# Gate and output of a linear attention layer with tokens on partitions, and one DMA transpose per block of 256 tokens

### What does this kernel compute?

```python
def gla_mixer(h, w_in, w_gate2, b_gate, head_norm, w_out):
    ...
    q, k, v, z, glr = jnp.split(proj, [...], axis=-1)
    ...
    def step(S, inp):
        ...
        att = jnp.where(mask, jnp.einsum('bhtd,bhsd->bhts', qe, ke), 0.0)
        o = jnp.einsum('bhts,bhse->bhte', att, vb) + jnp.einsum('bhtd,bhde->bhte', qe, S)
        ...
    o = o * lax.rsqrt(jnp.mean(o * o, axis=-1, keepdims=True) + EPS)   # per-head RMSNorm
    o = o.reshape(B, L, D_INNER) * head_norm.astype(jnp.float32)
    y = o.astype(h.dtype) * jax.nn.silu(z)
    return y @ w_out
```

### Which lines change?

In every block of a GLA unit but the first, z and the output are computed with tokens on partitions, in matmuls of 512 columns. The sum of the head norm then runs along a row: ScalarE squares with an accumulated sum, and makes the factor of one number per token. GpSimd multiplies the gate by the head norm's gain (`scale_sg`, with the gain as a row in `hrow`), VectorE multiplies output, factor and gate into `yT`, and one DMA transpose, issued by SyncE, brings the block's 256 tokens (128 in the last block) to the channel layout that `outp` reads. The matmul with ones, the adds of GpSimd before it and `scale_y` remain for a unit's first block only. `yt`, `rs` and `os` shrink; `mask` moves ahead of `gate_sz(t, 0)`.

```diff
+def by_token(t):
+    return is_gla(t) and T[t][2] > 0
+def parts(t):
+    return 1 if by_token(t) and T[t][2] == NB - 1 else 2
...
+    def turned(t, c):
+        if parts(t) == 1:
+            return yT[:, 0:512].rearrange("p (k m) -> p k m", k=4)
+        return yT[:, :].rearrange("p (k c m) -> p k c m", k=4, c=2)[:, :, c, :]
...
+    def normed_late(t):
+        return is_gla(t) and not by_token(t)
... (z)
+            if by_token(t):
+                Wz = Wt[s][2][:, :].rearrange("p (kc n) -> p kc n", kc=8)
+                for c, (o, m) in enumerate(CHUNKS[b]):
...
+                    for kc in range(8):
+                        ins = h.matmul(PS[c][:, :], lhsT=hnT[:, kc, c0 + o:c0 + o + m], rhs=Wz[:, kc, :], start=kc == 0, stop=kc == 7)
+                    ins.then_inc(*z_full.up((t, c)))
+                return
... (outp)
+            if by_token(t):
+                for landed in outputs_in(t):
+                    h.wait_ge(*landed)
... (core)
+            if by_token(t):
+                h.matmul(PS[5][:, :], lhsT=am[par][:, o:o + m], rhs=vb[gc % 3][:, :], start=True, stop=False)
+                for dc in range(2):
+                    ins = h.matmul(PS[5][:, :], lhsT=qe[par][:, dc, o:o + m], rhs=Sb[(gc + 1) % 2][dc][:, :], start=False, stop=dc == 1)
...
-                if is_gla(t - 1) and not rows_late(t):
+                if normed_late(t - 1):
                     rows(t - 1)
... (square_out, ScalarE)
+                h.activation(out=turned(t, c), in_=PS[5][:, :].rearrange("p (k m) -> p k m", k=4), func=AF.Square, accum_out=ssq[:, c:c + 1]).then_inc(*o2_done.up((t, c)))
...
+                h.activation(out=rt[:, c:c + 1], in_=ssq[:, c:c + 1], func=AF.Ln, scale=1.0 / 512, bias=epsc[:, 0:1]).then_inc(*rt_step.up((t, c, 0)))
+                h.wait_ge(*rt_step.at((t, c, 0)))
+                h.activation(out=rt[:, c:c + 1], in_=rt[:, c:c + 1], func=AF.Exp, scale=-0.5).then_inc(*rt_step.up((t, c, 1)))
... (gate_sz, VectorE)
+                h.tensor_tensor(out=s, in0=PS[k][:, :], in1=s, op=ALU.mult).then_inc(*sz_gated.up((t, k)))
... (gate_out, VectorE)
+                h.wait_ge(*rt_step.at((t, c, 1)))
+                h.wait_ge(*sg_scaled.at((t, c)))
+                h.scalar_tensor_tensor(out=turned(t, c), in0=PS[5][:, :].rearrange("p (k m) -> p k m", k=4), scalar=rt[:, c:c + 1],
+                                       in1=zt[c][:, :].rearrange("p (k m) -> p k m", k=4),
+                                       op0=ALU.mult, op1=ALU.mult).then_inc(*yt_done.up((t, c)))
...
-                gate_sz(t, 0)
                 mask(t)
+                gate_sz(t, 0)
... (GpSimd)
+        def scale_sg(t, k):
...
+            h.tensor_tensor(out=zt[k][:, :], in0=s, in1=hrow[:, :], op=ALU.mult).then_inc(*sg_scaled.up((t, k)))
...
-            if is_gla(t - 1):
+            if normed_late(t - 1):
                 scale_y(t - 1)
             load_weights(t)
... (SyncE)
+            if by_token(t):
+                h.wait_ge(*out_full.at((t - 3, 3)))
+                if parts(t) == 2:
+                    h.wait_ge(*yt_done.at((t, 1)))
+                    h.dma_start_transpose(out=Y[t % 3][:, :, :].rearrange("p k (c m) -> p (k c) m", c=2),
+                                          in_=yT[:, :]).then_inc(*y_in[t % 2].up(t, 16))
+                else:
+                    h.wait_ge(*yt_done.at((t, 0)))
+                    h.dma_start_transpose(out=Y[t % 3][:, :, 0:128], in_=yT[:, 0:512]).then_inc(*y_in[t % 2].up(t, 16))
```

More of the change, by code:

```diff
@@ L150, in program @@
     cst = dt("cst", [128, 512])
+    hrowp = dt("hrowp", [8, 128, 512])
     out = nc.dram_tensor("out", [128, 8 * SEQ], F32, kind="ExternalOutput").ap()
@@ L177, in program @@
     Y = [sb("Y%d" % i, [128, 4, 256], BF16) for i in range(3)]
+    hrow = sb("hrow", [128, 512], F32)
     arena = sb("arena", [128, ARENA // 4], F32)
@@ L194, in program @@
     SB = over("SB", 28032, F32, [128, 4, 272])
[L195 to L200, removed]
+    yt = over("yt", 23680, F32, [128, 4, 144])
+    yT = over("yT", 23680, BF16, [128, 1024])
+    o2 = over("o2", 25984, BF16, [128, 4, 128])
+    o2s = over("o2s", 27008, F32, [128, 2, 128])
+    rs = over("rs", 28032, F32, [128, 144])
+    os_ = over("os", 28608, BF16, [128, 144])
+    am = [over("am%d" % i, 28896 + 512 * i, BF16, [128, 256]) for i in range(2)]
+    zt = [over("zt%d" % i, 29920 + 1024 * i, BF16, [128, 512]) for i in range(2)]
+    ssq = over("ssq", 31968, F32, [128, 2])
+    rt = over("rt", 32000, F32, [128, 2])
     PS = [E(nc.psum_tensor("ps%d" % i, [128, 512], F32)) for i in range(8)]
@@ L226, in program @@
     kd_in = [[[signal("kd_in%d%d%d" % (p, dc, i)) for i in range(2)] for dc in range(2)] for p in range(2)]
+    y_in = [signal("y_in%d" % p) for p in range(2)]
+    hrow_in, sg_scaled, rt_step = [signal(k) for k in ("hrow_in", "sg_scaled", "rt_step")]
     sums_end, sql_end = signal("sums_end"), signal("sql_end")
@@ L267, in kd_waits, with gate_used, outputs_in @@
         return kd_in[t % 2][dc][c if b == 0 else 0].at(t)
+    def gate_used(t, k):
+        if is_pool(t):
+            return y_gated.at((t, k))
+        u = t if k < parts(t) else t - 1
+        return sg_scaled.at((u, k)) if by_token(u) else sz_gated.at((u, 2 * k + 1))
+    def turned(t, c):
+        if parts(t) == 1:
+            return yT[:, 0:512].rearrange("p (k m) -> p k m", k=4)
+        return yT[:, :].rearrange("p (k c m) -> p k c m", k=4, c=2)[:, :, c, :]
+    def outputs_in(t):
+        return [y_in[t % 2].at(t)]
     GW = {"q": 0, "k": 1}
@@ L278, in out_bank @@
         return ((6, 2, 7, 4) if summed(now) or scaled(now) else (6, 7, 2, 4))[gg]
-    def rows_late(t):
-        return T[t][2] == 0
+    def normed_late(t):
+        return is_gla(t) and not by_token(t)
     def stat_bank(lb):
@@ L302, in z @@
             pool = li % 2 == 0
+            if by_token(t):
+                Wz = Wt[s][2][:, :].rearrange("p (kc n) -> p kc n", kc=8)
+                for c, (o, m) in enumerate(CHUNKS[b]):
+                    if g == 0:
+                        h.wait_ge(*hn_done.at((li, b, 7)))
+                    bank(c, (sz_gated, (t, c)))
+                    for kc in range(8):
+                        ins = h.matmul(PS[c][:, :], lhsT=hnT[:, kc, c0 + o:c0 + o + m], rhs=Wz[:, kc, :], start=kc == 0, stop=kc == 7)
+                    ins.then_inc(*z_full.up((t, c)))
+                return
             for k in halves:
@@ L344, in outp @@
                     h.wait_ge(*w_in[s][2 if li % 2 == 0 else 3][q].at((ui, "o")))
-            h.wait_ge(*(f_step.at((t, "y")) if li % 2 == 0 else y_scaled.at(t)))
+            if by_token(t):
+                for landed in outputs_in(t):
+                    h.wait_ge(*landed)
+            else:
+                h.wait_ge(*(f_step.at((t, "y")) if li % 2 == 0 else y_scaled.at(t)))
             for gg in range(4):
@@ L473, in core @@
             bank(5, (yt_done, (t, c)))
+            if by_token(t):
+                h.matmul(PS[5][:, :], lhsT=am[par][:, o:o + m], rhs=vb[gc % 3][:, :], start=True, stop=False)
+                for dc in range(2):
+                    ins = h.matmul(PS[5][:, :], lhsT=qe[par][:, dc, o:o + m], rhs=Sb[(gc + 1) % 2][dc][:, :], start=False, stop=dc == 1)
+                ins.then_inc(*core_full.up((t, c)))
+                return
             po = PS[5][:, 0:4 * m].rearrange("p (f m) -> p f m", f=4)
@@ L516, in pe @@
                 z(t, (1,))
-                if is_gla(t - 1):
-                    rows(t - 1)
                 u(t)
@@ L534, in pe @@
                 v(t, 0)
-                if is_gla(t - 1) and rows_late(t):
-                    rows(t - 1)
                 if len(CHUNKS[T[t][2]]) > 1:
@@ L574, in sig_a @@
         def sig_a(t, k):
-            n = BLOCKS[T[t][2]][1]
+            if k >= parts(t):
+                return
+            n = 256 if by_token(t) else BLOCKS[T[t][2]][1]
             h.wait_ge(*z_full.at((t, k)))
             if t > 0:
-                h.wait_ge(*(y_gated.at((t - 1, k)) if is_pool(t - 1) else sz_gated.at((t - 1, 2 * k + 1))))
+                h.wait_ge(*gate_used(t - 1, k))
             h.activation(out=sg[k][:, :, 0:n], in_=iview(k, n), func=AF.Exp, scale=-1.0).then_inc(*sig_step.up((t, k, 0)))
         def sig_b(t, k):
-            s = sg[k][:, :, 0:BLOCKS[T[t][2]][1]]
+            if k >= parts(t):
+                return
+            s = sg[k][:, :, 0:256 if by_token(t) else BLOCKS[T[t][2]][1]]
             h.wait_ge(*sig_step.at((t, k, 0)))
@@ L695, in square_out @@
             m = CHUNKS[T[t][2]][c][1]
+            h.wait_ge(*core_full.at((t, c)))
+            if by_token(t):
+                if normed_late(t - 1):
+                    h.wait_ge(*y_scaled.at(t - 1))
+                else:
+                    h.wait_ge(*y_in[(t - 1) % 2].at(t - 1))
+                h.activation(out=turned(t, c), in_=PS[5][:, :].rearrange("p (k m) -> p k m", k=4), func=AF.Square, accum_out=ssq[:, c:c + 1]).then_inc(*o2_done.up((t, c)))
```

(56 more changed lines are left out.)

### What did one profiled run look like?

The page is one execution under the profiler, slowest core; times in us unless marked ns, Lnnn a source line. Parts: engine busy times, 40 slices in busy tenths (PEclk is TensorE's granted clock), DMA queues, the critical chain, the costliest instruction groups (busy, mean ns, idle before and its releaser), DMA issues.

```text
span 1979.6 us, 53345 instructions; the slowest of 8 cores (1972.8 to 1979.6 us)
## 1 busy us (share of the span) xinstructions
PE 1876.3 (95%) x17762; PEld 1527.7 (77%) x17762; DVE 1312.7 (66%) x2263; ACT 1255.1 (63%) x2488; POOL 1004.0 (51%) x1142
## 2 busy tenths in 40 slices
PE   6799999979999999999989999998999999999994
PEld 4688888867777777777778988887777777777773
DVE  4665566787766666666765656657766666666776
ACT  4555455667666666667865455466776766666784
POOL 3448965775333333326573798557333233333454
PEclk8899999999999999999999999999999999999997
DMA  9422222321222213213131223232122122221012
GB/s 189 97 39 44 39 44 34 54 39 23 46 43 42 41 30 51 40 23 47 23 50 27 48 33 55 30 58 44 27 43 45 26 47 42 43 42 28 10 63 118
DMA packets 77848, 92.42 MB, mean 47 GB/s; under 512 B 42256, under 2 KB 44688, under 8 KB 75792
## 3 DMA queue, kind: packets, MB, share of 16 engines
q0 software_dynamic: 36576, 65.75, 21.4%
q1 hardware_dynamic: 41008, 23.25, 4.5%
HBM read 135.83 MB, written 8.39 MB: 73 GB/s over the span
## 4 chain that ended last, share of the span: by engine, by line
PE 84%; ACT 4%; DVE 4%; issue 3%; POOL 3%; DMA 1%; ACTq 0%; DVEq 0%; POOLq 0%
PE ps L352 21%; PE ps L315 20%; PE ps L419 11%; PE ps L332 10%; PE ps L439 10%; PE ps L461 3%; PE ps L368 3%; PE ps L479 3%; PE ps L476 1%; DMA W<-wpack 1%; DVE hnT L868 1%; PE ps L400 1%; PE ps L448 1%; POOL sqA L1095 1%; POOL SB L1157 1%
## 5 line engine op out<-in xcount | busy, mean ns | idle before, releaser
L352 PE MATMUL ps<-Y,W 128*128 128x256 bf16 (+2 forms) x4608 | 480.3, 263 | 22.0 <-POOL Y L1163 8.0
L315 PE MATMUL ps<-hnT,W 128*128 128x256 bf16 (+2 forms) x4608 | 482.3, 263 | 6.1 <-DVE Y L828 4.4
L352 PEld LDWEIGHTS ps<-Y,W 128*128 128x128 bf16 x4608 | 412.1, 99 | 66.6 <-issue 24.2
L315 PEld LDWEIGHTS ps<-hnT,W 128*128 128x128 bf16 x4608 | 414.4, 99 | 60.2 <-issue 10.2
L857 DVE TENSOR_TENSOR h<-h,ps 128x512 f32<-128x512 f32 (+2 forms) x576 | 342.0, 625 | 97.7 <-PE ps L352 91.5
L689 ACT ACTIVATE Sb<-S,el 128x512 bf16<-128x512 f32 x256 | 174.0, 718 | 226.8 <-DVE S L957 221.4
L1163 POOL TENSOR_TENSOR Y<-yt,rs 128x1024 bf16<-128x1024 f32 (+2 forms) x72 | 152.9, 2124 | 286.1 <-ACT rs L712 286.1
L419 PE MATMUL ps<-hnT,W 128*128 128x256 bf16 (+2 forms) x2304 | 252.8, 264 | 0.0
L1179 POOL TENSOR_TENSOR o2s<-o 128x256 f32<-128x256 bf16 (+1 forms) x132 | 86.5, 655 | 318.9 <-ACT o L700 318.5
L419 PEld LDWEIGHTS ps<-hnT,W 128*128 128x128 bf16 x2304 | 209.1, 99 | 44.6 <-issue 1.6
L332 PE MATMUL ps<-hnT,W 128*128 128x256 bf16 (+2 forms) x2304 | 239.4, 262 | 2.9 <-DVE hnT L868 2.3
(11 more groups left out here) (97 smaller groups left out, 2566.7 us busy)
## 6 DMA issues: line engine op xcount, KB each, us to landing
W<-wpack POOLq DMA_DIRECT2D x240, 256.0 KB, 4.9
out<-h SPq DMA_DIRECT2D x7, 1024.0 KB, 3.9
h<-x SPq DMA_DIRECT2D x5, 1024.0 KB, 10.7
kd<-ke SPq DMA_TRANSPOSE x144, 3.4
h<-x POOLq DMA_DIRECT2D x2, 1024.0 KB, 18.9
out<-h SPq DMA_DIRECT2D x2, 512.0 KB, 3.7
h<-x SPq DMA_DIRECT2D x1, 576.0 KB, 6.3
h<-x SPq DMA_DIRECT2D x1, 512.0 KB, 7.2
```

The lines of the kernel that those rows point to most:

```text
L315: ins = h.matmul(pz[:, f, :], lhsT=w, rhs=hnT[:, kc, c0:c0 + n], start=kc == 0, stop=kc == 7)
L352: ins = h.matmul(po[:, f, :], lhsT=Wo[:, kc, (2 * gg + f) * 128:(2 * gg + f + 1) * 128], rhs=Y[t % 3][:, kc, lo:n], start=kc == 0, stop=kc ...
```

### How fast was the old version?

| | |
|---|---|
| median of 3 runs | 1980.38 us (1980.32 to 1980.43) |
| the profiled execution's own time | 1981.44 us |
| its span on the slowest core | 1979.6 us |
| TensorE matmul busy | 1876.3 us (95%) |
| VectorE / ScalarE / GpSimd busy | 1312.7 / 1255.1 / 1004.0 us |
| chain of work that ended last | PE 84%; ACT 4%; DVE 4%; issue 3%; POOL 3%; DMA 1% |
| gate and v-like matmuls, L315 (z) and L439 (v) busy | 482.3 us in 4608 and 232.8 us in 1024 instructions |

### What did the forecast say?

The prediction took TensorE, busy 95% of the span, as the bound: 1980.4 - 8.4 - 2 - 9.7 + 8 + 2 = 1970, put at 1968 us for earlier weight loads. Range 1950 to 1988 us.

### Did it help?

Slower: a run takes 3.0% more time than it did.

The changed kernel takes 2040.0 us (median) against 1980.4 us: a ratio of 1.0296, 95% interval 1.0276 to 1.0316. It is 60 us slower where 12 us less were forecast.

The account below looks back on a forecast made before the run.

Parts of the forecast that it names:

- TensorE bounds the kernel: Whole kernel: TensorE is busy for 95% of the span, running from z to the output projection with no wait that matters.
- The two small steps cost perhaps 0.5 us: ScalarE's two small steps take perhaps 0.5 us of the 8.5 us between gated output ready and projection start.
- z and the row matmul save 0.15 us per block: TensorE, 56 full blocks: z gains about 0.04 us and the dropped matmul with ones 0.11 us, 8.4 us in all.
- the rest 2 us: TensorE: the last blocks and the wider output matmuls together save 2 us.
- the 9.7 us wait: The wait for the sums of GpSimd, 9.7 us in 7 places, goes.
- The large transpose takes 5 us: Output transpose, four times a key transpose's bytes: estimated to land in 5 us, in time in a full block.
- awaited about 1 us in each of eight short blocks: Last block of each of eight units: some 4.5 us remain for the transpose; waits of about 1 us give back 8 us.
- The end of the kernel loses about 2 us: End of the kernel: about 2 us are lost, added to the forecast time.
- 2 us less for weight loads that start earlier: Weight loads, no longer behind the scaling of GpSimd, start earlier: the forecast goes from 1970 to 1968 us.
- The way to slower that was named: Transpose takes time by its bytes or meets weight loads, 1 us late in 56 blocks, 4 us in short ones: about 2040 us.

### Why was the prediction wrong?

The cause. The new head norm makes one number per token on ScalarE in a row of steps that wait for each other (a square that also sums, a read of the sum, Ln, Exp). These steps stand in two queues, which run in the program's order: in ScalarE's, ahead of the next block's gates and of the copy of v out of PSUM, and, by a wait, in VectorE's, ahead of its adds to the residual and the next state (in the block looked at VectorE stood idle for 1.25 us, with the adds behind). TensorE then waits for the copied v, 41.2 us in 54 places (3.9 us before), and where one unit follows another for ScalarE's gates and VectorE's adds as well. With Ln and Exp left out and all else kept, the kernel took 1972.1 us instead of 2040.0 us. Both queues count: with only VectorE's wait for the steps taken away it took 1999.3 us (granted clock 0.98 on all cores, as in the 2040.0 us), and with only ScalarE freed, the steps replaced by copies on GpSimd, 2009.2 us, of which some 11 us came from that edit's copies waiting behind weight loads.

- "TensorE bounds the kernel, so what counts is what leaves its queue and whether the new transpose is awaited." This is the step that failed. TensorE was 95% busy, but ScalarE ran level with it: a waiting state update starts 0.94 us after the copy of v starts, as the changed kernel shows, and in the full block looked at it started 1.09 us after it before the change, so v was 0.15 us early. It came 1.0 us later after it. The waits of TensorE before were small and so seemed to clear ScalarE; they only showed that it was not late yet.
- "The two small steps cost perhaps 0.5 us", taken off the transpose's 8.5 us alone. The size was short: 0.85 us more in ScalarE's queue from the square to the next work (1.34 against 0.49 us). And the place was wrong: the same steps delayed everything behind them on ScalarE and VectorE, 0.86 us in the block looked at, and there are 56 such blocks. Of the 0.85 us, Ln and Exp take 0.75 us, as with the two left out the next work started 0.59 us after the square; their own lengths are 0.295 and 0.203 us, and the rest are the gaps in which each waits for the one before. The remaining 0.10 us are the read of the sum. The Trainium skill, ScalarE: Activation LUTs, "What ACT_TABLE_LOAD costs", gives an operation of ScalarE a fixed 0.28 us with a bias from a pointer and 0.186 us with constants only. The trace agrees within 0.02 us, with the 0.295 us for Ln and 0.203 us for Exp.
- "z and the row matmul save 0.15 us per block, 8.4 us, the rest 2 us, and the 9.7 us wait goes." Right: TensorE's busy time fell by 17 us in the run without the small steps (1876.3 to 1859.4 us), by 10 us in the run in which only VectorE did not wait for them (1866.0 us), and the wait vanished. Of the 17 and 9.7 us only 8 us showed in the time even without the steps, as the next unit's keys now wait for VectorE's gate (8.3 us) and the transpose is late once (9.4 us).
- "The large transpose takes 5 us and is awaited about 1 us in each of eight short blocks, 8 us." The sum was nearly right, by luck: the waits were 7.6 us, but 1.3 us of them in one short block and 6.3 us in one full block, where four weight loads went out around the transpose and it landed after 10.0 us. At the median it landed in 3.1 us.
- "The end of the kernel loses about 2 us", and 2 us less for weight loads that start earlier. No run isolates these two. From the last block's scores to the end it is 37.4 us against 36.1 us, and TensorE's wait for weights did not fall (6.8 us against 5.3 us).
- The way to slower that was named, transposes late by their bytes or by the weight loads at some 2040 us, has the right time by chance and the wrong reason. The loads are not idle, though: in a run that moved the small steps to GpSimd they went out together with the transpose in 49 of the 56 full blocks, landing took 7.2 us at the median, and TensorE waited 62.0 us for it.

### What carries over to other kernels?

A matmul engine at 95% says nothing about how far the others are behind it: before adding a step to an engine, look in the timeline at how early its next product is ready when the matmul takes it, and price the step as its length plus the gap to what it depends on. Small steps that depend on each other should not stand in a queue ahead of work that others await; let independent work stand in their wait: with two of VectorE's four adds moved ahead of the gating that waits for the steps, and nothing left out, the kernel took 2003.8 and 2005.3 us instead of 2040.0 us. When a wait in one queue moves, look also at what the queue issues behind it, here the weight loads: in one run they came to go out beside the transposes, in the next they held up the copies behind them. And when two waits of one engine are freed in turn, compare the runs block by block, as an edit can bring a cost of its own in a few blocks only.

### What did the runs show of the hardware that was not expected?

- A DMA transpose of 128x1024 (256 KB) landed in 3.1 us at the median, the same as one of 128x256 in the kernel before; its issue took 1.23 us, against 1.215 us (median).
- Weight loads of 256 KB that went out together with it made it late by their number. In the run with the small steps on GpSimd it landed in 3.0 to 3.2 us with no load near, in 4.9 to 5.3 us with one, 6.4 to 8.2 us with two and 8.6 to 11.6 us with three or four. With loads issued some 10 us ahead, as in most blocks of the changed kernel, it landed in 3.1 us at the median.
- An accumulated sum on ScalarE is a second instruction of 0.19 us, and the step that reads it started 0.8 us after the square's start (650.57 to 651.38), 0.2 us after the end of the 0.58 us square.
